# A loop of two experts per turn, with fixed weight slots, in place of an unrolled ring of weight loads

## The chip, the cores and the metric

The kernel runs on one core of a Trainium2 chip. The metric is the device time of one execution in microseconds; the median of three runs stands for a kernel. A profiled execution gives the trace that is read here. The engines are TensorE (PE), VectorE (DVE), ScalarE (ACT), GpSimd (POOL) and SyncE (SP, which issues the DMAs).

## The reference, cut to what matters

Two transformer blocks work on 256 tokens of width 1024. The second block ends in a mixture of 32 experts, of which each token uses four:

```python
logits = (hf @ w_router + b_router).astype(jnp.float32)
top_val, top_idx = lax.top_k(logits, TOP_K)
gates = jax.nn.softmax(top_val, axis=-1)
...
hh = xb @ w1[e] + b1[e]
return swiglu_clamped(hh) @ w2[e] + b2[e]
...
out = jnp.einsum('tk,tkd->td', gates.astype(y.dtype), y)
```

All is float32. w1 of one expert has 1024 x 2048 values (8 MB), w2 has 1024 x 1024 (4 MB), so the 32 experts' weights are 384 MB, each read once.

## The kernel before, in words

Up to about 530 us the kernel computes the first block, the second block's attention and the routing. Then the experts' phase begins. The experts are taken in an order that is made on the chip (the table `passes`): two experts first, then pairs of a light and a heavy one, so that the odd turns are the heavy ones. An expert's tokens are worked off 32 at a time, and one such portion is a pass. Turn j (the j-th expert in that order) therefore has a number of passes that is known only at run time, and TensorE, VectorE and ScalarE each read from `passes` the first pass and the number of passes of a turn, and run an inner loop over them.

A turn has an up half and a down half. An up pass (`up_pass`, L1333; its matmuls L1306 in `up1`) multiplies the tokens by w1, gathers the next pass's tokens (L1264) and turns the hidden values (L1346). A down pass (`down_pass`, L1349; its matmuls L1325 in `down1`) scatters the earlier result (L1296) and multiplies by w2. TensorE's order is ups 0, downs 0, ups 1, and then, for j from 2 to 31, ups j and downs j-1, and downs 31 at the end. In the kernel before, that is a Python loop, so TensorE's code is written out for all turns; the code of VectorE (L2568) and ScalarE (L1947) already is a loop of 15 iterations of two experts.

Weights come in pieces of 2 MB (128 partitions of 16 KB): pieces 0 to 3 of a turn are w1, 4 and 5 are w2. There are 11 slots for them in SBUF, 8 of them side by side in `low`, 3 in `high_part`. `EXPERT_PIECES` lists all 192 pieces in the order in which TensorE uses them, and piece n goes to slot n % 11. SP loads the first 11 pieces before the routing is known (it knows turns 0 and 1 in advance) and then runs through the rest of the list (L448 on): for piece n it waits until the piece that held the slot, n - 11, was used in the last pass of its turn (`released`, L441 on), and issues the load. The semaphores that tell of use are `wused` (up pieces 0 to 2, three per pass), `w1` (up piece 3), `w2_half` (down piece 4) and `w2` (down piece 5). From piece 72 on, two neighbouring pieces of one matrix that fall into neighbouring slots in `low` are loaded together with one DMA of 4 MB (`DOUBLE`, `expert_pieces`, L405); there are 36 of them. The last piece of all comes in two halves of 1 MB. TensorE waits in `loader` (L1385) on the slot's semaphore for a constant, worked out by Python.

All weight loads go through SP's one queue, in program order; TensorE reaches a piece only after its load has landed.

## Time and profile before

| what | value |
|---|---|
| median of three runs | 1447.84 us (1447.49 to 1448.01) |
| profiled execution | 1447.14 us, span 1445.4 us |
| TensorE matmul busy | 1310.7 us (91%) |
| VectorE, ScalarE busy | 533.5 us, 398.5 us |
| mean granted TensorE clock | 0.981 |
| DMA in all | 508.46 MB, mean 352 GB/s |
| instruction fetch, queue q8 | 75 packets, 1.23 MB |
| instruction fetch, queue q14 | 19 packets, 0.16 MB |
| weight loads by SP | 36 of 4 MB, 119 of 2 MB, 2 of 1 MB |

Times in the trace count from the span's start. The span is 1.7 us shorter than the device time. The matmul rows of L1306 (64 to a pass) and L1325 (64 to a pass) tell the passes of each turn: turns 0 to 31 have 1, 1, 1, 3, 1, 4, 1, 2, 1, 2, 1, 3, 1, 2, 1, 2, 1, 3, 1, 2, 1, 2, 1, 3, 1, 2, 1, 2, 1, 3, 1 and 1 passes, 53 in all. The experts' phase begins at 534 us with ups 0; the last weights land at 1433.1 us.

### The profile page before, as it was taken

The page shows a single profiled execution, that of the slowest core. Times are in us where ns is not written, and L with a number is a line of the kernel's source. Part 1 is how long each engine was busy: PE and PEld are TensorE (multiplying, and loading weights), DVE is VectorE, ACT ScalarE, POOL GpSimd, SP SyncE. Part 2 cuts the span into 40 slices and gives each one's busy share as a digit, 9 for nine tenths or more (in the row PEclk, how much of TensorE's full clock was granted, in tenths as well). Part 3 has the DMA queues.
Part 4 walks back from the last instruction along what each step waited for, and adds up shares of the span by engine and source line. Part 5 has one row for each costly group of instructions (what it writes and reads, how often), then busy time and mean ns, then how long its engine had stood idle before and what let it go on. Part 6 is the DMA issues. An engine that isn't in the chain of part 4 may idle for free.

```text
span 1445.4 us, 32784 instructions
## 1 busy us (share of the span) xinstructions
PE 1310.7 (91%) x13192; PEld 792.7 (55%) x13192; DVE 533.5 (37%) x1082; ACT 398.5 (28%) x742; POOL 0.2 (0%) x4
## 2 busy tenths in 40 slices
PE   9999999999999998999999899786997879978896
PEld 8998679998688663343444344232443334433343
DVE  6833677885597762212121122111221212111122
ACT  6734445553455641111111111010110101111112
POOL 0000000000000000000000000000000000000000
PEclk9999999999999999999999999999999999999999
DMA  9431985455773599999999999999999999999995
GB/s 366 176 118 59 397 337 197 189 193 194 269 316 114 219 394 432 426 426 428 427 428 427 426 429 431 433 426 427 436 425 427 432 428 428 433 426 429 435 423 245
DMA packets 31342, 508.46 MB, mean 352 GB/s; under 512 B 3504, under 2 KB 3632, under 8 KB 4912
## 3 DMA queue, kind: packets, MB, share of 16 engines
q1 hardware_dynamic: 31248, 507.08, 83.9%
q8 instruction: 75, 1.23, 0.3%
q14 instruction: 19, 0.16, 0.0%
HBM read 506.02 MB, written 1.05 MB: 351 GB/s over the span
## 4 chain that ended last, share of the span: by engine, by line
PE 63%; DMA 22%; DVE 6%; ACT 4%; issue 3%; SPq 0%; DVEq 0%; ACTq 0%
PE acc L1306 21%; DMA low<-in_w 15%; PE acc L535 9%; PE acc L1325 8%; DMA high_part<-in_w 5%; PE acc L1296 3%; PE acc L1264 3%; PE acc L998 2%; PE acc L573 2%; DMA low<-in_stream 2%; PE acc L1271 1%; PE acc L574 1%; DVE w_lo L1506 1%; ACT high_part L1925 1%; PE acc L1346 1%
## 5 line engine op out<-in xcount | busy, mean ns | idle before, releaser
L1306 PE MATMUL acc<-low,high_part 128*32 128x512 f32 x2384 | 290.3, 617 | 51.0 <-DMA low<-in_w 38.6
L2519 DVE TENSOR_SCALAR high_part<-acc 128x256 f32<-128x256 f32 x53 | 22.5, 424 | 505.9 <-PE acc L1306 505.9
L1306 PEld LDWEIGHTS acc<-low,high_part 128*32 128x32 f32 x2384 | 86.8, 113 | 212.5 <-issue 160.6
L1325 PE MATMUL acc<-low,high_part 128*32 128x256 f32 x2624 | 152.6, 383 | 8.2 <-DMA low<-in_w 8.2
L1923 ACT ACTIVATE high_part<-high_part 128x256 f32<-128x256 f32 x53 | 22.1, 417 | 470.5 <-DVE high_part L2519 470.5
L1506 DVE TENSOR_TENSOR w_lo<-low,w_hi 128x4096 fp32r<-128x4096 f32 (+1 forms) x30 | 130.5, 4352 | 35.7 <-ACT w_hi L1500 35.3
L1306 PE MATMUL acc<-high_part 128*32 128x512 f32 x1008 | 121.3, 608 | 12.5 <-DMA high_part<-in_w 9.1
L1325 PEld LDWEIGHTS acc<-low,high_part 128*32 128x32 f32 x2624 | 82.4, 110 | 71.9 <-issue 18.2
L1500 ACT ACTIVATE w_hi<-low 128x4096 fp32r<-128x4096 f32 (+1 forms) x28 | 99.8, 3569 | 56.4 <-DMA low<-in_stream 50.7
L1296 PE MATMUL acc<-high_part 32*128 32x256 f32 x864 | 77.1, 425 | 14.9 <-ACT high_part L1940 11.6
L535 PE MATMUL acc<-x_hi,w_hi 128*128 128x256 f32 x352 | 85.5, 284 | 0.8 <-DVE x_lo L1534 0.7
L535 PE MATMUL acc<-x_lo,w_hi 128*128 128x256 f32 x352 | 85.0, 283 | 0.0
L1306 PEld LDWEIGHTS acc<-high_part 128*32 128x32 f32 x1008 | 37.1, 111 | 80.4 <-issue 64.4
L2558 DVE COPY high_part<-high_part 128x256 f32 x53 | 15.6, 294 | 164.4 <-PE acc L1296 164.4
L1940 ACT ACTIVATE high_part<-acc 128x256 f32<-128x256 f32 x53 | 20.3, 383 | 179.7 <-PE acc L1325 179.7
L535 PEld LDWEIGHTS acc<-x_hi,w_hi 128*128 128x128 f32 x352 | 67.5, 192 | 1.7 <-issue 0.9
L535 PEld LDWEIGHTS acc<-x_lo,w_hi 128*128 128x128 f32 x352 | 67.5, 192 | 0.0
L1264 PE MATMUL acc<-high_part 128*32 128x256 f32 x864 | 58.9, 387 | 0.0
L1296 PEld LDWEIGHTS acc<-high_part 32*128 32x128 f32 x864 | 34.6, 183 | 42.3 <-ACT high_part L1940 22.6
L1264 PEld LDWEIGHTS acc<-high_part 128*32 128x32 f32 x864 | 32.7, 113 | 39.7 <-issue 32.7
L1271 PE MATMUL acc<-high_part 128*128 128x128 f32 x108 | 23.6, 300 | 26.8 <-ACT high_part L1925 26.4
L1325 PE MATMUL acc<-high_part 128*32 128x256 f32 x768 | 44.9, 381 | 0.9 <-DMA high_part<-in_w 0.9
(499 smaller groups left out, 1803.0 us busy)
## 6 DMA issues: line engine op xcount, KB each, us to landing
low<-in_w SPq DMA_DIRECT2D x36, 4096.0 KB, 36.2
low<-in_w SPq DMA_DIRECT2D x68, 2048.0 KB, 28.6
high_part<-in_w SPq DMA_DIRECT2D x51, 2048.0 KB, 33.4
low<-in_stream SPq DMA_DIRECT2D x41, 2048.0 KB, 8.1
high_part<-in_stream SPq DMA_DIRECT2D x4, 2048.0 KB, 12.1
high_part<-in_natb SPq DMA_DIRECT2D x1, 2048.0 KB, 13.5
low<-in_w SPq DMA_DIRECT2D x2, 1024.0 KB, 41.3
high_part<-in_rows SPq DMA_DIRECT2D x1, 1536.0 KB, 14.1
```

Source lines behind the costliest of these rows:

```text
L535: return nc.tensor.matmul(o, w[:, k, cols], x[:, k, :], **flags)
L573: return nc.tensor.matmul(o, w[:, k, cols], x[:, k, :], skip_group_check=True, **flags)
L998: last = mm(bank(2 * t + h), g[:, k, 128 * t:128 * t + 128], wh[:, o:o + 512], start=(k == 0 and g is gh), stop=False)
L1264: last = mm(flat[32 * q:32 * q + 32, 3072:3328], SEL[:, t, :], rows[:, t, 256 * q:256 * q + 256], start=(t == 0), stop=(t == T - 1))
L1271: last = nc.tensor.transpose(flat[:, 3584 + 128 * b:3584 + 128 * b + 128], GS[:, 128 * b:128 * b + 128], ident)
L1296: last = mm(flat[:, o:o + 256], SGT[r, 128 * t:128 * t + 128], YS[r, :], start=False, stop=False, skip_group_check=True)
L1306: last = mm(flat[32 * q:32 * q + 32, 2048:2560], XG[:, b, 32 * kk:32 * kk + 32], wp[:, 2048 * b + 512 * q:2048 * b + 512 * q + 512], start ...
L1325: last = mm(flat[32 * q:32 * q + 32, 2816:3072], AT[:, 128 * (c % 2) + 32 * (c // 2):128 * (c % 2) + 32 * (c // 2) + 32], wp[:, 1024 * (c ...
L1500: eng.activation(HI[i % 2][:, 0:w], slot[:, 0:w], ACT.Copy).then_inc(S("hi_act"), 1)
L1506: v.tensor_tensor(LO[s][:, 0:w], ring[:, s, 0:w], HI[i % 2][:, 0:w].bitcast(F32), ALU.subtract).then_inc(S("lo_ready"), 1)
L1923: f(SIG, GLU, ACT.Sigmoid, scale=1.702).then_inc(S("sig"), 1)
L2519: ts(GLU, flat[:, 2048:2304], 7.0, None, ALU.min).then_inc(S("glu"), 1)
```

## The change

The 32 turns are no longer written out on TensorE and SP. TensorE runs a loop of 15 iterations of two experts, like VectorE and ScalarE before, and SP one of 14; the first turns and the ends stand outside. TensorE's order of work is the same.

For that, a piece's slot must not depend on the turn but only on whether the turn is even or odd. `expert_slot` gives even turns slots 0 to 3 for the up pieces and slot 10 for piece 4, odd turns slots 4 to 7 and slot 8, and piece 5 of every turn slot 9. A load therefore waits for another piece than before: pieces 0 to 4 of turn j for the same piece of turn j-2, piece 5 for piece 5 of turn j-1. SP issues the loads in the order in which these slots come free: up pieces of turn j+2, piece 5 of turn j, piece 4 of turn j+1, and so on. All loads are of one piece, except that the last piece still comes in two halves. Table entries are read at an index that is computed from the loop's counter, and TensorE's wait for a slot is for a computed count. TensorE reads the passes of an odd turn a second time, before its downs.

The first 11 loads are the same pieces as before, in part in another order and in other slots (piece 4 of turn 0 instead of piece 4 of turn 1 is the one loaded far ahead into slot 10).

```diff
@@ -48,21 +48,14 @@
 NPMAX = 64
 NE = 32
 
-EXPERT_PIECES = [(0, r) for r in range(6)] + [(1, r) for r in range(5)]
-for _j in range(2, NE):
-    EXPERT_PIECES += [(_j, r) for r in range(4)] + [(_j - 1, r) for r in ((5,) if _j == 2 else (4, 5))]
-EXPERT_PIECES += [(NE - 1, 4), (NE - 1, 5)]
-PLACE = {_piece: _n for _n, _piece in enumerate(EXPERT_PIECES)}
-assert len(PLACE) == 6 * NE
-DOUBLE = {_n for _n, (_j, _r) in enumerate(EXPERT_PIECES) if _r % 2 == 0 and EXPERT_PIECES[_n + 1] == (_j, _r + 1)
-          and _n % NSLOT < NLOW - 1 and 6 * NSLOT + 6 <= _n < 6 * NE - 4}
-ARRIVAL, _loads = {}, {}
-for _n in range(6 * NE):
-    if _n - 1 in DOUBLE:
-        ARRIVAL[_n] = ARRIVAL[_n - 1]
-    else:
-        _loads[_n % NSLOT] = _loads.get(_n % NSLOT, 0) + 1
-        ARRIVAL[_n] = (_n % NSLOT, _loads[_n % NSLOT])
+NAHEAD = 2
+
+
+def expert_slot(odd, r):
+
+    return 4 * odd + r if r < 4 else 9 if r == 5 else (10, 8)[odd]
+
+
 
 CO, _at = {}, 0
 for _n, _w in (("ident", P), ("ones", P), ("slot", P), ("before", P), ("count", NPMAX),
@@ -385,81 +378,90 @@
             for piece_ in (("in2", 4), ("in2", 3), ("out", 0)):
                 load(N_OF[piece_])
             sp.wait_ge(S("ada"), SIDE[-1] + 1)
-            sp.dma_start(slot_of(NSLOT - 1), w2[1:2, :, 0:NPIECE].rearrange("a p n -> (a p) n")).then_inc(S(f"slot{NSLOT - 1}_loaded"), 16)
+            sp.dma_start(slot_of(NSLOT - 1), w2[0:1, :, 0:NPIECE].rearrange("a p n -> (a p) n")).then_inc(S(f"slot{NSLOT - 1}_loaded"), 16)
             for piece_ in (("in2", 5), ("out", 1)):
                 load(N_OF[piece_])
 
-            def expert_piece(e, n):
-
-                r = EXPERT_PIECES[n][1]
-                if n == 6 * NE - 1:
-                    for signal, c in ((f"slot{n % NSLOT}_loaded", 0), ("last_half", NPIECE // 2)):
-                        sp.dma_start(slot_of(n)[:, c:c + NPIECE // 2],
-                                     w2[bass.ds(1 * e, 1), :, NPIECE + c:NPIECE + c + NPIECE // 2].rearrange("a p n -> (a p) n"))\
-                          .then_inc(S(signal), 16)
-                    return
+            def expert_piece(e, odd, r):
+
+                s = expert_slot(odd, r)
                 half = slice(NPIECE * (r % 2), NPIECE * (r % 2) + NPIECE)
                 src = w1[bass.ds(2 * e + r // 2, 1), :, half] if r < 4 else w2[bass.ds(1 * e, 1), :, half]
-                sp.dma_start(slot_of(n), src.rearrange("a p n -> (a p) n"))\
-                  .then_inc(S(f"slot{n % NSLOT}_loaded"), 16)
-
-            def expert_pieces(e, n):
-
-                r, s = EXPERT_PIECES[n][1], n % NSLOT
-                src = w1[bass.ds(2 * e + r // 2, 1)] if r < 4 else w2[bass.ds(1 * e, 1)]
-                sp.dma_start(at(NPIECE * s, 2 * NPIECE), src.rearrange("a p n -> (a p) n"))\
-                  .then_inc(S(f"slot{s}_loaded"), 16)
+                sp.dma_start(slot_of(s), src.rearrange("a p n -> (a p) n")).then_inc(S(f"slot{s}_loaded"), 16)
+
+            def last_piece(e):
+
+                s = expert_slot(1, 5)
+                for signal, c in ((f"slot{s}_loaded", 0), ("last_half", NPIECE // 2)):
+                    sp.dma_start(slot_of(s)[:, c:c + NPIECE // 2],
+                                 w2[bass.ds(1 * e, 1), :, NPIECE + c:NPIECE + c + NPIECE // 2].rearrange("a p n -> (a p) n"))\
+                      .then_inc(S(signal), 16)
 
             sp.wait_ge(*used(N_OF["in2", 5]))
-            expert_piece(0, 2)
-            expert_piece(1, 7)
+            expert_piece(0, 0, 2)
+            expert_piece(1, 1, 3)
             sp.wait_ge(S("sc_in"), 16)
-            expert_piece(0, 4)
+            expert_piece(1, 1, 0)
             sp.dma_start(B2, b2).then_inc(S("b_in"), 16)
             sp.wait_ge(*used(N_OF["out", 0]))
-            expert_piece(0, 1)
-            expert_piece(1, 6)
+            expert_piece(0, 0, 1)
+            expert_piece(1, 1, 2)
             sp.wait_ge(S("nat_ov"), 4)
-            expert_piece(0, 5)
+            expert_piece(1, 1, 1)
             sp.wait_ge(*used(N_OF["out", 1]))
-            expert_piece(0, 0)
-            expert_piece(0, 3)
+            expert_piece(0, 0, 0)
+            expert_piece(0, 0, 3)
             sp.wait_ge(S("logits"), 1)
-            expert_piece(1, NLOW + 1)
+            expert_piece(0, 0, 5)
             sp.wait_ge(S("h2r"), T)
-            expert_piece(1, NLOW)
+            expert_piece(1, 1, 4)
             sp.wait_ge(*step("cum_in"))
 
             def expert_in_turn(j):
 
-                return sp.value_load(passes[0:1, 72 + j:73 + j], min_val=0, max_val=NE - 1)
+                return sp.value_load(passes[0:1, bass.ds(j + 72, 1)], min_val=0, max_val=NE - 1)
 
             def last_pass(j):
 
-                return sp.value_load(passes[0:1, 72 + NE + j:73 + NE + j], min_val=0, max_val=NPMAX - 1)
-
-            def released(last, r):
-
-                if r < 3:
+                return sp.value_load(passes[0:1, bass.ds(j + 72 + NE, 1)], min_val=0, max_val=NPMAX - 1)
+
+            def up_pieces(j, odd):
+
+                last, e = last_pass(j - NAHEAD), expert_in_turn(j)
+                for r in range(3):
                     sp.wait_ge(S("wused"), 3 * last + r + 1)
-                else:
-                    sp.wait_ge(S(("w1", "w2_half", "w2")[r - 3]), last + 1)
-
-            of_last, of_expert = None, None
-            for n in range(NSLOT, 6 * NE):
-                if n - 1 in DOUBLE:
-                    continue
-                j, r = EXPERT_PIECES[n + 1 - NSLOT if n in DOUBLE else n - NSLOT]
-                if of_last != j:
-                    last, of_last = last_pass(j), j
-                turn = EXPERT_PIECES[n][0]
-                if of_expert != turn:
-                    e, of_expert = expert_in_turn(turn), turn
-                released(last, r)
-                if n in DOUBLE:
-                    expert_pieces(e, n)
-                else:
-                    expert_piece(e, n)
+                    expert_piece(e, odd, r)
+                sp.wait_ge(S("w1"), last + 1)
+                expert_piece(e, odd, 3)
+
+            def down_piece_4(j, odd):
+
+                last, e = last_pass(j - NAHEAD), expert_in_turn(j)
+                sp.wait_ge(S("w2_half"), last + 1)
+                expert_piece(e, odd, 4)
+
+            def down_piece_5(j, odd):
+
+                last, e = last_pass(j - 1), expert_in_turn(j)
+                sp.wait_ge(S("w2"), last + 1)
+                expert_piece(e, odd, 5)
+
+            up_pieces(2, 0)
+            down_piece_5(1, 1)
+            down_piece_4(2, 0)
+            up_pieces(3, 1)
+            with sp.Fori(1, NE // 2 - 1) as i:
+                up_pieces(2 * i + 2, 0)
+                down_piece_5(2 * i, 0)
+                down_piece_4(2 * i + 1, 1)
+                up_pieces(2 * i + 3, 1)
+                down_piece_5(2 * i + 1, 1)
+                down_piece_4(2 * i + 2, 0)
+            down_piece_5(NE - 2, 0)
+            down_piece_4(NE - 1, 1)
+            last, e = last_pass(NE - 2), expert_in_turn(NE - 1)
+            sp.wait_ge(S("w2"), last + 1)
+            last_piece(e)
             for t in range(T):
                 sp.wait_ge(S("x5"), t + 1)
                 sp.dma_start(out[:, 1024 * t:1024 * t + 1024], X[:, t, :]).then_inc(S("stored"), 16)
@@ -1382,48 +1384,50 @@
             pe.wait_ge(S("b1_parts"), B1PARTS)
             pe.wait_ge(*step("cum_in"))
 
-            def loader(j):
+            def loader(half_j, odd):
 
                 def loaded(r):
-                    n = PLACE[j, r]
-                    s, count = ARRIVAL[n]
-                    pe.wait_ge(S(f"slot{s}_loaded"), 16 * (slot_base[s] + count))
-                    return slot_of(n)
+                    s = expert_slot(odd, r)
+                    loads = half_j + 1 if r < 5 else 2 * half_j + odd + 1
+                    pe.wait_ge(S(f"slot{s}_loaded"), 16 * loads + 16 * slot_base[s])
+                    return slot_of(s)
 
                 return loaded
 
             def passes_of(j):
 
-                return (pe.value_load(passes[0:1, j:j + 1], min_val=0, max_val=NPMAX - 1),
-                        pe.value_load(passes[0:1, j + NE:j + NE + 1], min_val=1, max_val=MAXPASS))
-
-            def ups(j, first, turns):
+                return (pe.value_load(passes[0:1, bass.ds(j, 1)], min_val=0, max_val=NPMAX - 1),
+                        pe.value_load(passes[0:1, bass.ds(j + NE, 1)], min_val=1, max_val=MAXPASS))
+
+            def ups(half_j, odd, first, turns):
 
                 with pe.Fori(0, turns) as r:
-                    up_pass(first + r, loader(j))
+                    up_pass(first + r, loader(half_j, odd))
 
             def last_half():
 
                 keep_busy(4, 2, NLASTING)
                 pe.wait_ge(S("last_half"), 16)
 
-            def downs(j, first, turns, made):
+            def downs(half_j, odd, first, turns, made, half=None):
 
                 with pe.Fori(0, turns) as r:
-                    down_pass(first + r, made, loader(j), last_half if j == NE - 1 else None)
+                    down_pass(first + r, made, loader(half_j, odd), half)
 
             first, turns = passes_of(0)
-            ups(0, first, turns)
+            ups(0, 0, first, turns)
             gates()
-            downs(0, first, turns, first + turns)
-            first, turns = passes_of(1)
-            ups(1, first, turns)
-            for j in range(2, NE):
-                next_first, next_turns = passes_of(j)
-                ups(j, next_first, next_turns)
-                downs(j - 1, first, turns, next_first + next_turns)
-                first, turns = next_first, next_turns
-            downs(NE - 1, first, turns, first + turns)
+            downs(0, 0, first, turns, first + turns)
+            ups(0, 1, *passes_of(1))
+            with pe.Fori(0, NE // 2 - 1) as i:
+                first, turns = passes_of(2 * i + 2)
+                ups(i + 1, 0, first, turns)
+                downs(i, 1, *passes_of(2 * i + 1), first + turns)
+                next_first, next_turns = passes_of(2 * i + 3)
+                ups(i + 1, 1, next_first, next_turns)
+                downs(i + 1, 0, first, turns, next_first + next_turns)
+            first, turns = passes_of(NE - 1)
+            downs(NE // 2 - 1, 1, first, turns, first + turns, last_half)
             n_passes = pe.value_load(passes[0:1, 64:65], min_val=NE, max_val=NPMAX - 1)
             pe.wait_ge(S("y_in"), n_passes + 1)
             pe.wait_ge(S("sgt_in"), n_passes + 1)
```

## Rows read from the trace of the kernel before

**Rows 1.** The page's part 2, 40 slices of 36.1 us

```profile
DMA  9431985455773599999999999999999999999995
GB/s 366 176 118 59 397 337 197 189 193 194 269 316 114 219 394 432 426 426 428 427 428 427 426 429 431 433 426 427 436 425 427 432 428 428 433 426 429 435 423 245
```

**Rows 2.** View by stretches, the experts' phase (length, then busy times)

```profile
540.00:1430.00 890.00, 777.07 (x8954) 334.05 (x8950) 157.17 (x531) 122.88 (x318) 0.00 (x0) 0.98 1.00 427
```

**Rows 3.** TensorE's waits: us in total, times, longest us

```profile
PE acc L1306 <- DMA low<-in_w: 38.6, 13, 5.8
...
PE acc L1325 <- DMA low<-in_w: 8.2, 5, 2.1
```

**Rows 4.** SP's timeline, three loads, each with its DMA row

```profile
538.40 0.36 SPq L403 DMA_DIRECT2D low<-in_w  x1
low<-in_w SPq DMA_DIRECT2D x1, 2048.0 KB, 7.2
...
614.79 0.33 SPq L403 DMA_DIRECT2D high_part<-in_w  x1
high_part<-in_w SPq DMA_DIRECT2D x1, 2048.0 KB, 30.2
...
643.47 0.33 SPq L403 DMA_DIRECT2D low<-in_w  x1
low<-in_w SPq DMA_DIRECT2D x1, 2048.0 KB, 35.8
```

**Rows 5.** TensorE's timeline, downs 3, ups 5 (first, last); an SP issue

```profile
627.96 3.66 PE L1325 MATMUL acc<-low,high_part 128*32 128x256 f32 x64
...
639.61 3.66 PE L1325 MATMUL acc<-low,high_part 128*32 128x256 f32 x64
...
643.69 1.07 PE L1306 MATMUL acc<-low,high_part 128*32 128x512 f32 x8 [0.42 <-issue]
...
672.66 1.07 PE L1306 MATMUL acc<-low,high_part 128*32 128x512 f32 x8
...
674.99 0.33 SPq L403 DMA_DIRECT2D low<-in_w  x1
```

**Rows 6.** View by stretches, after two waits (clock third from end)

```profile
941.30:943.90 2.60, 2.60 (x16) 0.63 (x20) 0.00 (x0) 0.00 (x0) 0.00 (x0) 0.50 1.00 429
...
999.80:1005.00 5.20, 5.20 (x28) 1.24 (x32) 0.00 (x0) 0.00 (x0) 0.00 (x0) 0.50 0.96 413
```

**Rows 7.** TensorE's timeline: the first matmuls of turn 2

```profile
565.07 1.91 PE L1306 MATMUL acc<-low,high_part 128*32 128x512 f32 x8 [1.45 <-issue]
```

**Rows 8.** TensorE's timeline, downs 29 (first, last of three); SP's last load

```profile
1395.80 3.66 PE L1325 MATMUL acc<-low,high_part 128*32 128x256 f32 x64
...
1407.44 3.66 PE L1325 MATMUL acc<-low,high_part 128*32 128x256 f32 x64
...
1390.81 1.21 SPq L397 DMA_DIRECT2D low<-in_w  x1
low<-in_w SPq DMA_DIRECT2D x1, 1024.0 KB, 42.3
```

**Rows 9.** DMA queue of 600 to 800 us, then of 900 to 1100 us

```profile
q1 hardware_dynamic: 5853, 85.25, 100.3%
...
q1 hardware_dynamic: 4076, 85.72, 100.2%
```

**Rows 10.** q8 in 540 to 1430 us; queues in 272 to 318 us; stretches

```profile
q8 instruction: 44, 0.72, 0.3%
...
q1 hardware_dynamic: 576, 8.39, 47.9%
q14 instruction: 1, 0.01, 0.0%
...
272.00:318.00 46.00, 46.00 (x386) 46.00 (x385) 37.72 (x49) 22.43 (x24) 0.00 (x0) 1.00 0.48 183
...
745.70:760.75 15.05, 14.32 (x170) 6.37 (x170) 2.53 (x8) 2.03 (x6) 0.00 (x0) 1.00 1.00 425
```

## The prediction

> **What bounds the kernel now.** First the two lines by slices. From slice 14 on (about 506 us) the DMA line holds 9, and from the next one the rate stays near 428 GB/s, until the last slice [rows 1]. The view by stretches says the same of the experts' phase, 540 to 1430 us: DMA share 1.00, TensorE busy 777 of 890 us [rows 2]. Then TensorE's waits: it stands for weights, 18 waits of up to 5.8 us and 46.8 us in all in the two rows shown [rows 3]. So the phase lasts as long as 192 pieces of 2 MB take to arrive, and the reader is to see that what counts is whether the queue ever runs empty. Before, it does not: SP issues each load as soon as its slot comes free, and the loads then wait some 30 us for their turn [rows 4].
>
> In what follows turn j is the j-th expert in order; pieces 0 to 3 of it are its up weights, 4 and 5 its down weights; "5(3)" is piece 5 of turn 3. Durations: two landings seven loads apart are at 614.79 + 30.2 = 645.0 and 643.47 + 35.8 = 679.3, so a load takes 4.9 us in a full queue; one issued into a nearly empty queue took 7.2, so first bytes come 2.3 us after the issue [rows 4]. A down pass follows the last by (639.61 - 627.96) / 2 = 5.8 us, and half of its 3.66 us of weight matmuls is 1.8. An up pass takes (672.66 - 643.69) / 3 = 9.66 us; its first slot's reload is issued 674.99 - 672.66 = 2.3 us after the pass begins; a new block of passes costs 0.4 us [rows 5].
>
> **What the change does to the order.** Both kernels have 11 slots and reload in SP's program order. In the ring that is the order of use, every slot reused 11 pieces later. After, pieces 0 to 4 are reused 12 pieces later, but all 32 pieces 5 share slot 9: 5(j) may load only when turn j-1's last down pass is over, and in SP's order it stands behind the four up pieces of turn j+2, which TensorE uses after it. Behind SP's new wait for slot 9 stand 4(j+1) and the up pieces of turn j+3, and TensorE waits for all of them. The number of loads issued by a given point of the work is the same; only 5(j) lands four places, 19.6 us, later. In a pair of short turns this costs nothing: TensorE waits at 5(j) instead of at the up pieces, and the queue still holds 5 loads. It costs where many passes follow the late piece before the next slot comes free.
>
> **Gap 1, turns 3 to 7.** Turn 3 has 3 passes, turn 5 has 4. 5(3) was the 17th load after the first eleven and becomes the 21st, which landed at 645.0 [rows 4]. TensorE reached it at 627.96 + 1.8 = 629.8 [rows 5], so it stands some 12 to 15 us. From 645.0: 1.8, two more down passes 11.6, then turn 5: 0.4, three up passes 29.0, 2.3 to the issue of turn 7's first piece = 690.1; first bytes 692.4. The last load that could be issued before it, the 28th, landed at 679.3 [rows 4]. In the kernel before, that slot's reload went out at 674.99 [rows 5], 4.3 us before the queue would have emptied. Gap: 13.1 us. After a wait of 5.8 us the granted clock was 0.50, 1.2 GHz, for a window of 2.6 us once and 5.2 us another time [rows 6], which costs 1.3 to 2.6 us of TensorE's time; I take 2.0 after each wait this long, 0 being the other end. Term: **15.1**.
>
> **Gap 2, turns 5 to 9.** First bytes of turn 7 at 694.4, then ten loads to 743.4. TensorE: rest of the up pass 7.4 from 692.1, down 4 6.2, ups 6 10.1, downs 5 0.4 + 23.2, and two register loads from the passes table, which now stand before each odd turn's downs. Two such loads exposed cost 1.45 instead of the usual 0.4 at the start of turn 2 [rows 7], so 1.4 at most for them and their index arithmetic, 0 if matmuls cover them. That is 740.8; 5(6) follows without a gap, 4(7) ends at 753.2; turn 7's first pass and the start of its second give first bytes of turn 9 at 740.8 + 0.4 + 9.7 + 2.3 + 2.3 = 755.5. Term: **2.3**.
>
> **The middle.** Turns 11, 17, 23 and 29 have 3 passes behind a turn of 2. From 5(9)'s landing to first bytes of turn 13: 1.8 + 5.8 + 0.4 + 19.3 + 2.3 + 2.3 = 31.9; the queue then holds 7 loads, 34.3. Margin 2.4, less 2.0 for the clock. Term 0; up to 3 in all if it is missed four times.
>
> **Gap 3, the end.** From 5(27)'s landing TensorE does 1.8 + 5.8, ups 29 (three passes, as its downs show [rows 8]) 29.4, down 28 6.2, ups 30 10.1, downs 29 0.4 + 1.4 + 17.4 = 72.5; issue and first bytes of 5(30) 2.5 more = 75.0. The queue holds 13 loads, 63.7. Gap 11.3, with the clock **13.3**. Then 5(31) waits for down 30: downs 29 ended 2.5 before first bytes of 5(30), so 10.1 + 6.2 + 2.5 - 2.5 = 16.3 against two loads, 9.8: **6.5**. Before, the last piece was issued at 1390.81 and landed 42.3 us later [rows 8], far ahead of need. What follows the last landing (12.3 us to the end of the span) does not change.
>
> **Single loads.** 36 loads of 4 MB become 72 of 2 MB. The queue moved 85.25 MB in 200 us of single loads and 85.72 MB in 200 us with 26 of 42 pieces in pairs [rows 9]. On 151 MB that is 2.0 us, or 3.2 if all were pairs: **2.6**. The extra issues lie on SP, which waits anyway.
>
> **Instruction fetch.** From the first landing of the phase, 538.40 + 7.2 = 545.6 [rows 4], to the last at 1433.1 are 887.5 us; 180 loads at 4.897 (34.28 / 7, unrounded) less 2.6 are 878.9. 8.6 us are left over, and in that stretch the instruction queue q8 moved 44 blocks on the same engines [rows 10]. I read them as the price of TensorE's unrolled code. Would the loop fetch less? The kernel already has a TensorE loop, L980: its second iteration, 272 to 318 us, repeats 386 matmuls and 385 weight loads, keeps TensorE busy 46.00 of 46.00 us, and q8 does not appear in its DMA table [rows 10]. The new body is no longer: one up and one down pass are 170 matmuls [rows 10], two of each 340. So fetches should end after the loop's first iteration: a gain of 8.6 x 36 / 44 = **7.0**; ends 0 and 8.6.
> The Trainium skill's page "Runtime: NRT & Kernel Launch", section "Instruction fetch mechanics", speaks against the change: fetch is sequential, and a taken branch to code outside a two-page window stalls for a fetch, so unrolled code is preferred. By it the sum would be about 1496 (second rival); the row of L980 shows no such stall.
>
> **The sum.** 15.1 + 2.3 + 13.3 + 6.5 = 37.2 of empty queue, + 2.6 - 7.0 = 32.8. The profiled execution took 1447.1 us, the runs' median is 0.7 above it: 1447.8 + 32.8 = 1480.6, say **1481**. With every unknown at its low end (clock 0, register loads 0, fetch 8.6, doubles 2.0): 37.2 - 4.0 - 2.8 + 2.0 - 8.6 = 23.8, 1472. At its high end (clock 2.6, middle 3, fetch 0, 3.2): 37.2 + 1.2 + 3 + 3.2 = 44.6, 1492.
>
> **Rivals.** (1) The queue never empties, and only fetch and load size count: 1447.8 - 7.0 + 2.6 = 1443. This decides if 5(3) lands before about 631, so that turn 5's up pieces are released when they were; that needs it at place 18 or earlier in the order. For it: a DMA share of 1.00 throughout and 30 us of queue. Against it: the order in the diff is plain, and at 674.99 the old queue had only 4.3 us left. (2) The loop's back edge stalls TensorE for a fetch. Price from 0 (L980) to about 4 us (first bytes in an empty queue 2.3, more behind a full one). One back edge lies on gap 2's path (before ups 6) and one on gap 3's (before ups 30): 8, and the 7.0 of fetch is not won: 1481 + 15 = 1496. (3) The change does not shorten fetching (blocks are fetched again in each iteration, in time): 1481 + 7 = 1488. (4) SP is late with its loads, since each group now reads two registers with computed indices. SP does this before its wait, with 5 or more loads queued, so nothing; within the range.
>
> **Chances.** Forecast 0.68, rival 2 0.10, rival 3 0.12, rival 1 0.08, no change by cancelling terms 0.02. The range runs from 1468 (a gap smaller by a few us) to 1496 and leaves out rival 1. A measurement of this kernel tells 0.2% (3 us) from no change; so faster 0.08, same 0.02, slower 0.90.
>
> **What would show it.** Right: the DMA line drops below 1.00 at about 680 to 692 and in the last 60 us only; TensorE's waits move from L1306 to L1325 behind slot 9; the last landing is issued less than 10 us before it lands; q8 blocks in the phase fall from 44 to about 8; SP shows no 4 MB load. Wrong: DMA share 1.00 between 675 and 700 (rival 1), TensorE idle some us at each second block of ups with nothing to wait for (rival 2), or more than 30 q8 blocks (rival 3).

## The result and the profile after

The changed kernel takes 1486.7 us in the median (1484.9 to 1487.9) against 1447.9; the ratio is 1.0267, 95% interval 1.0249 to 1.0285, so about 38.7 us slower. The prediction was 1481, range 1468 to 1496.

The two lines by slices first (the page's part 2, 40 slices of 37.2 us), to be set against [rows 1].

```profile
DMA  8432995445861899995999999999999999999975
GB/s 356 171 115 69 390 365 189 170 177 197 327 261 58 355 414 426 428 428 209 429 407 430 429 424 430 427 429 429 396 430 429 426 430 426 428 430 427 403 306 198
```

The line of 9s now has a hole in slice 18 (669 to 706 us, 209 GB/s), and it falls off in the last two slices, where before only the last did. Where does the queue run empty? SP's timeline, three loads and the last pair, each with its row of the DMA view (KB, us from issue to landing), set against [rows 4, 8]:

```profile
621.19 0.34 SPq L390 DMA_DIRECT2D high_part<-in_w  x1
high_part<-in_w SPq DMA_DIRECT2D x1, 2048.0 KB, 24.3
...
665.21 0.33 SPq L390 DMA_DIRECT2D high_part<-in_w  x1
high_part<-in_w SPq DMA_DIRECT2D x1, 2048.0 KB, 14.5
...
695.53 0.33 SPq L390 DMA_DIRECT2D low<-in_w  x1
low<-in_w SPq DMA_DIRECT2D x1, 2048.0 KB, 7.2
...
1466.76 0.86 SPq L396 DMA_DIRECT2D high_part<-in_w  x2
high_part<-in_w SPq DMA_DIRECT2D x2, 1024.0 KB, 5.6
```

The first is 5(3): landed at 621.19 + 24.3 = 645.5, where 645.0 was forecast. In the kernel before it landed at 603.74 + 21.7 = 625.4 (its rows stand below), so it comes 20.0 us later, where 19.6 was forecast. The second is the 28th load, landed at 679.7. The next one, the first piece of turn 7, is issued only at 695.5 and lands at 702.7: 23.0 us after the 28th, where a full queue would take 4.9. That is gap 1, 18.1 us. The last pair of halves is issued 7 us before it has landed; before, 42.3 us lay between [rows 8]. 5(3) in the kernel before:

```profile
603.74 0.33 SPq L403 DMA_DIRECT2D low<-in_w  x1
low<-in_w SPq DMA_DIRECT2D x1, 2048.0 KB, 21.7
```

What TensorE does meanwhile, from 5(3)'s landing to turn 5's fourth up pass (its timeline), and the granted clock there (view by stretches, clock third from the end):

```profile
645.50 3.64 PE L1327 MATMUL acc<-high_part 128*32 128x256 f32 x32 [6.99 <-DMA high_part<-in_w]
...
652.60 4.76 PE L1327 MATMUL acc<-high_part 128*32 128x256 f32 x64
...
659.53 3.66 PE L1327 MATMUL acc<-high_part 128*32 128x256 f32 x64
663.91 1.06 PE L1308 MATMUL acc<-low,high_part 128*32 128x512 f32 x8 [0.72 <-issue]
...
693.17 1.06 PE L1308 MATMUL acc<-low,high_part 128*32 128x512 f32 x8 [0.23 <-ACT high_part L1931]
```

```profile
645.40:650.00 4.60, 3.99 (x36) 1.74 (x40) 0.00 (x0) 0.38 (x1) 0.00 (x0) 0.50 1.02 435
650.00:654.90 4.90, 4.90 (x42) 2.12 (x42) 0.90 (x3) 0.38 (x1) 0.00 (x0) 0.50 1.00 428
654.90:660.00 5.10, 4.59 (x76) 2.24 (x72) 0.90 (x3) 0.65 (x2) 0.00 (x0) 1.00 1.00 427
```

TensorE starts from the piece in the moment it lands, and then runs for 9.4 us (645.5 to 654.9) at a granted clock of 0.50, 1.2 GHz. Everything after that hangs on it: two more down passes, three up passes, then the slot.

TensorE's waits from 538 us on (us in total, times, longest us), after:

```profile
PE acc L1327 <- DMA high_part<-in_w: 39.4, 8, 8.2
PE acc L1308 <- issue: 28.6, 31, 1.9
...
PE acc L1298 <- issue: 24.6, 15, 1.7
```

and of the kernel before, beside [rows 3], the two rows of the same kind and the other waits for weights:

```profile
PE acc L1306 <- issue: 11.9, 27, 1.5
...
PE acc L1306 <- DMA high_part<-in_w: 9.1, 5, 3.0
...
PE acc L1325 <- DMA high_part<-in_w: 0.9, 1, 0.9
...
PE acc L1296 <- issue: 0.5, 3, 0.2
```

The waits for weights moved from the up passes to the down passes, as forecast. But the sum of them fell, from 38.6 + 8.2 + 9.1 + 0.9 = 56.8 to 39.4, and the waits of kind issue (register reads, starts of loops) rose from 12.4 to 53.2. Read by waits alone, the loss of 38.7 would seem to be TensorE's loop overhead, which grew by 40.8. The experiments show that at most a small part of it is.

Instruction fetch (DMA view; packets, MB, share), 540 to 1475 us and then 640 to 1475 us, where q1 is the only row:

```profile
q8 instruction: 5, 0.08, 0.0%
...
q1 hardware_dynamic: 23301, 337.16, 95.3%
```

q8 moves five blocks in the whole phase, the last at 622.2 us, as the loop's second iteration begins, and none after that, against 44 [rows 10].

### The profile page after: what moved, and what is told of

Same layout as the page of the kernel before. It is cut to its first block, busy times and chain, and to the rows that moved or that the text cites. A ratio compares the mean times of both kernels' runs of the same rounds, so it can differ in the third digit from the quotient of the medians.

```text
span 1486.1 us, 33595 instructions
## 1 busy us (share of the span) xinstructions
PE 1325.4 (89%) x13192; PEld 782.4 (53%) x13193; DVE 534.9 (36%) x1082; ACT 398.3 (27%) x742; POOL 0.2 (0%) x4
## 4 chain that ended last, share of the span: by engine, by line
PE 70%; DMA 13%; DVE 6%; issue 5%; ACT 5%; SPq 0%; DVEq 0%; ACTq 0%
PE acc L1308 22%; PE acc L1327 13%; DMA high_part<-in_w 11%; PE acc L537 8%; PE acc L1298 5%; PE acc L1266 3%; DMA low<-in_stream 2%; PE acc L1000 2%; PE acc L575 2%; PE acc L1273 1%; PE acc L576 1%; DVE w_lo L1510 1%; PE acc L1360 1%; PE acc L1348 1%; ACT high_part L1929 1%
## 5 line engine op out<-in xcount | busy, mean ns | idle before, releaser
L1308 PE MATMUL acc<-low,high_part 128*32 128x512 f32 x3392 | 386.5, 595 | 34.6 <-issue 29.4
L1327 PE MATMUL acc<-high_part 128*32 128x256 f32 x3392 | 218.3, 412 | 39.4 <-DMA high_part<-in_w 39.4
L1308 PEld LDWEIGHTS acc<-low,high_part 128*32 128x32 f32 x3392 | 110.0, 110 | 262.7 <-issue 257.9
L2523 DVE TENSOR_SCALAR high_part<-acc 128x256 f32<-128x256 f32 x53 | 22.5, 425 | 462.4 <-PE acc L1308 462.4
L1327 PEld LDWEIGHTS acc<-high_part 128*32 128x32 f32 x3392 | 109.6, 118 | 142.1 <-DMA high_part<-in_w 44.2
L1510 DVE TENSOR_TENSOR w_lo<-low,w_hi 128x4096 fp32r<-128x4096 f32 (+1 forms) x30 | 130.5, 4353 | 38.4 <-ACT w_hi L1504 38.1
L1298 PE MATMUL acc<-high_part 32*128 32x256 f32 x864 | 86.2, 471 | 38.1 <-issue 24.6
L537 PE MATMUL acc<-x_hi,w_hi 128*128 128x256 f32 x352 | 85.5, 284 | 1.3 <-DVE x_lo L1538 0.7
L1944 ACT ACTIVATE high_part<-acc 128x256 f32<-128x256 f32 x53 | 20.3, 383 | 232.0 <-PE acc L1327 232.0
L1298 PEld LDWEIGHTS acc<-high_part 32*128 32x128 f32 x864 | 38.0, 201 | 69.0 <-issue 43.6
L1266 PE MATMUL acc<-high_part 128*32 128x256 f32 x864 | 56.9, 379 | 0.0
L1942 ACT ACTIVATE high_part<-acc 128x256 f32<-128x256 f32 x53 | 20.3, 383 | 122.9 <-PE acc L1298 122.9
L1266 PEld LDWEIGHTS acc<-high_part 128*32 128x32 f32 x864 | 29.3, 110 | 39.7 <-issue 31.0
L537 PE MATMUL acc<-x_hi,w_lo 128*128 128x256 f32 x352 | 44.1, 283 | 0.0
L575 PE MATMUL acc<-x_hi,w_hi 128*128 128x256 f32 x176 | 43.9, 289 | 0.0
## 6 DMA issues: line engine op xcount, KB each, us to landing
high_part<-in_stream SPq DMA_DIRECT2D x4, 2048.0 KB, 12.2
high_part<-in_natb SPq DMA_DIRECT2D x1, 2048.0 KB, 14.7
```

What stands on the lines that cost most here:

```text
L537: return nc.tensor.matmul(o, w[:, k, cols], x[:, k, :], **flags)
L575: return nc.tensor.matmul(o, w[:, k, cols], x[:, k, :], skip_group_check=True, **flags)
L1266: last = mm(flat[32 * q:32 * q + 32, 3072:3328], SEL[:, t, :], rows[:, t, 256 * q:256 * q + 256], start=(t == 0), stop=(t == T - 1))
L1298: last = mm(flat[:, o:o + 256], SGT[r, 128 * t:128 * t + 128], YS[r, :], start=False, stop=False, skip_group_check=True)
L1308: last = mm(flat[32 * q:32 * q + 32, 2048:2560], XG[:, b, 32 * kk:32 * kk + 32], wp[:, 2048 * b + 512 * q:2048 * b + 512 * q + 512], start ...
L1327: last = mm(flat[32 * q:32 * q + 32, 2816:3072], AT[:, 128 * (c % 2) + 32 * (c // 2):128 * (c % 2) + 32 * (c // 2) + 32], wp[:, 1024 * (c ...
```

## The experiments

Two theories first. A (the prediction's): piece 5 comes four places too late in SP's queue, and what follows it on TensorE keeps the slots occupied until the queue is empty. B: TensorE's loop costs 40 us of reads and loop starts. Ratios are to the kernel before, run in the same series. "Queue empty" is the time without a running packet from the phase's first to its last landing, in stretches of 0.4 us or more; "weights" and "issue" are TensorE's waits from 538 us on; "q8" counts instruction blocks from 540 us to the last landing. All but the ratio come from one profiled execution of each kernel.

| kernel | ratio (95%) | queue empty, us | weights, us | issue, us | q8 |
|---|---|---|---|---|---|
| before | 1 | 0 | 56.8 | 12.4 | 45 |
| after | 1.0267 (1.0249 to 1.0285) | 38.1 | 39.4 | 53.2 | 5 |
| 1 TensorE written out | 1.0293 (1.0264 to 1.0322) | 26.6 | 71.9 | 34.3 | 45 |
| 2 slots of the last pieces | 1.0258 (1.0238 to 1.0278) | 18.0 | 40.8 | 51.3 | 7 |
| 3 ScalarE issues piece 5 | 1.0142 (1.0123 to 1.0161) | 14.7 | 18.1 | 52.1 | 5 |
| 4 pieces 4, 5 far ahead | 1.4382 (1.4358 to 1.4406) | 587 | 537.5 | 24.4 | 5 |
| 5 reads at the loop's head | 1.0273 (1.0246 to 1.0299) | 35.3 | 42.9 | 51.5 | 5 |
| 6 = 3 and 5 | 1.0134 (1.0117 to 1.0151) | 20.1 | 30.1 | 51.3 | 5 |
| 7 before, single loads | 1.0015 (1.0006 to 1.0025) | 0 | 53.5 | 13.9 | 45 |
| 8 before, reads twice | 1.0061 (1.0043 to 1.0080) | 0 | 32.4 | 33.7 | 45 |
| 9 piece 5 two places earlier | 1.0168 (1.0151 to 1.0185) | 22.5 | 25.1 | 53.1 | 6 |
| 10 = 3, reads beside matmuls | 1.0117 (1.0100 to 1.0134) | 15.5 | 64.0 | 18.0 | 5 |
| 11 ring, piece 5 four places later | 1.0387 (1.0370 to 1.0404) | 25.6 | 90.6 | 13.4 | 43 |
| 12 = 10 and 2 | 1.0096 (1.0079 to 1.0113) | 8.8 | 64.2 | 17.5 | 8 |

**1. TensorE written out, slots as changed**

```diff
-            with pe.Fori(0, NE // 2 - 1) as i:
+            for i in range(NE // 2 - 1):
```

> The loop on TensorE is written out again for all 32 turns; slots, SP's loop and the order of the loads stay as in the changed kernel. Theory (shared slot 9 empties the queue): the gaps stay, 45.1 us less some 3 us of index arithmetic in them; the instruction queue moves its some 44 blocks again in the phase, which costs about 7: 1486.7 - 3 + 7 = 1491 us, range 1486 to 1495, and the 29th load is again issued some 15 us after the 28th has landed. Rival (back edges and register loads of the loop are the loss): most of the loss goes, 1448 to 1460. Rival (the loop saves no fetch): 1480 to 1486.

1486.7 us, no different from the loop. TensorE's waits from 538 us on, and q8 in 540 to 1475 us:

```profile
PE acc L1327 <- DMA high_part<-in_w: 67.0, 13, 9.5
...
PE acc L1298 <- issue: 21.3, 15, 1.5
PE acc L1308 <- issue: 13.0, 31, 1.4
PE acc L1308 <- DMA low<-in_w: 4.9, 2, 3.0
```

```profile
q8 instruction: 45, 0.74, 0.3%
```

19 us of issue waits went, 32 us of waits for weights came. The first reading of B falls: loop overhead that is taken away comes back as waiting for piece 5. The queue was empty for 26.6 us and not 38.1 (the 29th load was issued 11.3 us after the 28th had landed, where some 15 were expected), and the fetch came back, so that the way from the first landing to the last hardly changed, 925.1 us against 927.5. Because the fetch came back at the same time, this run alone leaves room for some us of loop overhead in the loss; run 10 asks again.

**2. Other slots for the last three pieces**

```diff
+            sp.wait_ge(S("wused"), 3 * last + 1)
+            expert_piece(e, 0, 5, 0)
...
+            moved.update({(0, 5): 0, (1, 4): 1, (1, 5): 2})
+            two_turns(NE // 2 - 2)
```

> Only the last three pieces get other slots: piece 5 of turn 30 goes to slot 0, piece 4 of turn 31 to slot 1, piece 5 of turn 31 to slot 2, which ups 30 set free; TensorE's last iteration stands outside the loop for that. Theory: the two gaps at the end (14.2 and 5.7 us) go, the gap after turn 5 and the small ones stay; written-out code of one iteration brings some 9 blocks of fetch back (1.7 us): 1486.7 - 19.9 + 1.7 = 1468.5, range 1463 to 1473. Rival (the loss is spread over the loop's iterations): within 5 us of 1486.7. Rival (TensorE is the bound at the end, so the waits only move): 1478 to 1487.

A miss: 1482.2 us, where 1468.5 was expected; the ratio lies within the interval of the change's own. SP's last two loads, and a stretch behind their landing:

```profile
1423.81 0.85 SPq L396 DMA_DIRECT2D low<-in_w  x2
```

```profile
1452.00:1470.00 18.00, 16.32 (x216) 7.92 (x208) 3.49 (x11) 3.98 (x9) 0.00 (x0) 1.00 0.00 1
```

The gaps at the end did go, and the last weights landed at 1452.6, 21 us sooner. By the ratios 1.3 us were won, which is within the noise. TensorE is busy to the end (16.32 of 18 us with the queue empty): after the wait for 5(27), which ends near 1373 in both kernels, it has no long wait left. The third expectation, that TensorE is the bound there, held (the time fits the second one too; the stretch decides).

**3. ScalarE issues piece 5**

```diff
+                downs(2 * i + 1)
+                piece_5(2 * i + 2)
```

> Piece 5 of every turn keeps slot 9, but ScalarE issues it on its own queue, right after the last down pass of the turn before; SP issues the rest in the same order. Theory (the loss is that piece 5 lands behind the up pieces queued ahead of it): it is issued when it was, but shares the engines with SP's queue, so that it lands some 12 us after its issue and not 24; the first gap shrinks by 12 and the clock's share, the one before the end by 12, the small ones go, the one of the last piece (5.7) stays: about 45 - 33 = 12 us of gaps are left, 1454, range 1448 to 1462. Rival (what counts is when slot 9 comes free, not the place in the queue): within 5 us of 1486.7. Rival (a second queue slows the loads, or ScalarE is late): over 1490.

1465.6 us, ratio 1.0142: 18 us won, half of the loss, though less than expected (the time lies above the range of 1448 to 1462). Issues of 540 to 1445 us (KB, median us to landing):

```profile
low<-in_w SPq DMA_DIRECT2D x119, 2048.0 KB, 33.5
high_part<-in_w SPq DMA_DIRECT2D x30, 2048.0 KB, 34.0
high_part<-in_w ACTq DMA_DIRECT2D x30, 2048.0 KB, 13.7
```

Slot 9 comes free no sooner: 5(3) is issued at 623.1, 1.9 us later than in the changed kernel, but lands at 637.5, 8.0 us sooner, as it does not stand behind the up pieces. A rival that blames the slot's release alone falls. But it is still 12.1 us later than in the kernel before, where it was issued at 603.7 and landed at 625.4: this part comes from the shared slot, which is free only after downs 2. A gap of 6.8 us after turn 5, one of 3.1 and some at the end stay.

**4. Pieces 4 and 5 far ahead**

```diff
             with sp.Fori(1, NE // 2 - 1) as i:
+                down_piece_4(2 * i + 1, 1)
+                down_piece_5(2 * i + 1, 1)
                 up_pieces(2 * i + 2, 0)
```

> Same slots, but SP issues the loads in the order of use, as in the ring: pieces 4 and 5 of turn j ahead of the up pieces of turn j+2. Theory (it is the shared slot, not the order in the program, that costs): now SP's wait for slot 9 holds back four up pieces whose slots are long free, so the queue empties at nearly every turn with several passes: replayed, the last landing comes 10 us later than in the changed kernel, 1497, range 1488 to 1508. Rival (the order of the issues is the loss, the slots would do): 1450 to 1470.

2080.9 us. The edit put pieces 4 and 5 of turn j ahead of the up pieces of turn j+1, not j+2, so it is not the order that the expectation speaks of, and that order stays untried. What it does show is the price of the opposite order: SP waited 1269 us for down passes to end, with up pieces behind it in its program whose slots were free, and the queue was empty for 587 us.

**5 and 6. The odd turn's reads at the head of the iteration**, with SP's and with ScalarE's issue of piece 5

```diff
+                odd_first, odd_turns = passes_of(2 * i + 1)
                 first, turns = passes_of(2 * i + 2)
                 ups(i + 1, 0, first, turns)
-                downs(i, 1, *passes_of(2 * i + 1), first + turns)
+                downs(i, 1, odd_first, odd_turns, first + turns)
```

> The changed kernel, but TensorE reads the odd turn's two table entries at the head of the iteration, ahead of the even ups, and not right before the odd downs, where 15 such reads stood in the open for 24.6 us. Theory (the late piece 5 sets the pace, and TensorE's own overhead only fills the waits, as the written-out loop showed, which saved 19 us of such overhead and gave it back in waits for weights): 1475 to 1483, and the waits of the down passes for piece 5 grow by some 12 us. Rival (TensorE's own work with its overhead is the path): all 15 to 20 us are won, 1466 to 1472.

> Both together: ScalarE issues piece 5 on its own queue, and the odd turn's entries are read at the head of the iteration. Theory (with piece 5 landing 10 us sooner the waits for it are gone, 18 us of waits for weights are left, and TensorE's overhead is what remains): the 20 us that the earlier read saves are now won until the queue is the bound again: 1447.8 - 7 (fetch) + 2.6 (single loads) + some 8 of gaps = 1451, range 1447 to 1457. Rival (what remains after ScalarE's issue is the cost of the second queue): 1460 to 1467.

Both told nothing apart: 1487.4 us, above both of its ranges, and 1467.3, at the upper end of the rival's, with issue waits of 51.5 and 51.3. The reads cost the same at the new place, since no matmul covers them there either. Run 10 repeats the question with an edit that removes them.

**7. The kernel before with single loads**

```diff
+DOUBLE = set()
```

> The kernel before with its 36 loads of 4 MB issued as 72 of 2 MB, nothing else. The prediction's term: +2.6, from rates of the queue with and without pairs; range +1 to +4 over the kernel before. Rival (size of the load costs nothing): within 1 us.

Ratio 1.0015 (1.0006 to 1.0025): 2.2 us (0.9 to 3.6). The term is confirmed.

**8. The kernel before with the odd turns' entries read twice**

```diff
+                if j % 2 == 0:
+                    first, turns = passes_of(j - 1)
                 downs(j - 1, first, turns, next_first + next_turns)
```

> The kernel before with the ring, but TensorE reads the two table entries of each odd turn a second time right before its downs, as the changed kernel does: 15 reads of some 1.5 us in the open, 22 us of TensorE. Theory (the ring has 57 us of waits for weights, and the queue is never empty, so overhead on TensorE is filled into them): 0 to +3 over the kernel before. Rival (TensorE is the path there too): +15 to +22.

1454.2 us, 8.8 over the kernel before: between the two. The profiled execution, 1448.7 us, shows why it can be little:

```profile
PE acc L1306 <- DMA low<-in_w: 27.0, 8, 5.8
...
PE acc L1296 <- issue: 21.3, 15, 1.5
PE acc L1306 <- issue: 12.4, 29, 1.4
```

The waits for weights fell by 24.4 us in all (table), the reads took 21.3 of that, and the queue was never empty. The other executions, with up to 1458.2 us, have no trace; their mean granted clock was lower, 0.971 to 0.974 against 0.976 here and 0.977 to 0.984 in the kernel before. So overhead on TensorE was not free in the ring either: reads of 21 us cost 9 by the ratio.

**9. Piece 5 two places earlier**

```diff
                 up_pieces(2 * i + 2, 0)
                 down_piece_5(2 * i, 0)
                 down_piece_4(2 * i + 1, 1)
+                up_pieces(2 * i + 2, 0, False)
```

Here `up_pieces` loads pieces 0 and 1, and with the last argument False pieces 2 and 3; piece 4 of the next turn goes ahead with piece 5.

> Only SP's order: pieces 5 and 4 go ahead of the last two up pieces of the group, and not behind all four, so that each piece 5 is issued two places earlier; slot 9 stays shared, TensorE's code is the same. Theory (the loss is the four places that piece 5 lost): about half of what ScalarE's issue and the ring show together; replayed piece by piece, the last landing comes 18 us sooner than in the changed kernel: 1469, range 1464 to 1476. Rival (slot 9 itself: an earlier issue only makes SP wait longer with two up pieces behind it): within 4 us of 1486.7 or over it.

1471.4 us, ratio 1.0168, as A said. 5(3) with its DMA row:

```profile
622.27 0.34 SPq L390 DMA_DIRECT2D high_part<-in_w  x1
high_part<-in_w SPq DMA_DIRECT2D x1, 2048.0 KB, 14.7
```

Issued 1.1 us later than in the changed kernel, landed at 637.0, 8.5 us sooner. Two of the four places, with nothing changed on TensorE, give back 14 of 39 us.

**10. ScalarE issues piece 5, the reads stand beside matmuls**

```diff
+                    if reads is not None and kk in (1, 3):
+                        reads(kk // 2)
...
+                ups(i + 1, 0, first, turns, reader(2 * i + 1, odd_p))
+                downs(i, 1, *odd_p, first + turns, None, reader(2 * i + 3, next_p))
```

> ScalarE issues piece 5, and TensorE reads the table entries of the odd turns inside the pass before, between two blocks of weight matmuls, one at a time. The reads that stood in the open (24.6 us ahead of the odd downs, and part of 28.6 ahead of the ups) then run beside matmuls: the waits of kind issue fall from 52 to some 20 us. Theory (what is left after ScalarE's issue is TensorE's overhead, which lengthens the way from piece 5 to the next free slot): gaps of 14.7 us shrink to about 5, 1455, range 1449 to 1460. Rival (the late piece and the clock alone): 1462 to 1467.

1463.5 us; the rival held. TensorE's waits:

```profile
PE acc L1303 <- DMA low<-in_w: 52.9, 11, 7.2
...
PE acc L1303 <- issue: 18.0, 16, 1.9
```

34 us of overhead were removed (52.1 to 18.0), and 46 us of waits for weights took their place (18.1 to 64.0). So B is not the loss: some 4 of the 39 us are TensorE's overhead by the ratios (1.0142 to 1.0117), and as the intervals overlap it may be none or some 7.

**11. The ring, with piece 5 four places later**

```diff
+            order = list(range(NSLOT, 6 * NE))
+            for t in range(2, NE - 2):
+                n = PLACE[t, 5]
+                order.remove(n)
+                order.insert(order.index(PLACE[t + 2, 3]) + 1, n)
+            for n in order:
```

> The kernel before, with its ring of slots, its written-out code and single loads only, but with SP's list in the changed kernel's order: pieces 5 of turns 2 to 29 go four places back, behind the up pieces of the turn after the next. No slot is shared. Theory (the four places are the loss, the shared slot only forces them): the time of the changed slots with written-out code, 1486.7, range 1478 to 1492, with the queue empty for some 15 us at about 680 us and again at the end. Rival (the shared slot itself): within 5 us of the single-load ring's 1448.8.

1503.0 us, ratio 1.0387: order alone, in the kernel before's slots and code, loses more than the whole change. 5(3) with its DMA row, and the page's line by slices:

```profile
615.56 0.34 SPq L402 DMA_DIRECT2D low<-in_w  x1
low<-in_w SPq DMA_DIRECT2D x1, 2048.0 KB, 29.4
```

```profile
DMA  8432984454942899995899999999999999999992
```

No slot is shared, so 5(3) is issued 5.6 us sooner than in the changed kernel, and it lands at 645.0 all the same, within 0.5 us; the hole is in the same slice, 16.4 us of empty queue. The landing follows the place, not the issue. That it is some 14 us worse than run 1 (1.0387 against 1.0293), which has the same order and TensorE written out as well, was not expected. No run tried its cause, but the two traces show where it arises. At 5(3) they agree within 0.4 us (645.0 and 645.3); then the slots differ in what frees them. In the ring the last up piece of turn 8 takes the slot of piece 4 of turn 5 and is issued at 744.6, in the last of downs 5; in run 1 it takes the slot of the last up piece of turn 6 and is issued at 712.7. It lands at 752.3 against 744.9, and by 5(27) the lag is 15 us (TensorE's wait for it ends at 1389.3 against 1374.2). So 1.0387 is not the price of the four places alone; 5(3)'s landing is the cleaner evidence. The empty queue at the end did not come either: the last weights land at 1471.0, 29.2 us before the end, and after 1451.4 TensorE waits for none.

**12. Runs 10 and 2 together**

> The loop at its best: ScalarE issues piece 5, the odd turns' entries are read beside matmuls, and the last three pieces take slots that ups 30 set free. Theory: the 5.7 us gap at the end goes and, as TensorE now has 64 us of waits for weights and so is not the bound, the time goes with it, less 1.7 of fetch for the iteration that stands outside the loop: 1459, range 1455 to 1463; the gap after turn 5 (9.8 us) stays, so it does not beat the kernel before. Rival (TensorE is the bound at the end, as it was with the tail's slots alone): 1462 to 1466.

1461.4 us, ratio 1.0096, the best of the loops, and 14 us behind the kernel before. The last weights landed at 1441.9, 7.7 us sooner than in run 10, and the time fell by about 3 (1.0117 to 1.0096, overlapping): from the last landing to the end are 16.8 us and not 12.2, so TensorE binds there again, as in run 2. What makes up the 14 us was not taken apart; the queue is empty only once more, for 8.8 us after turn 5. No run points to a loop that beats the ring.

## Why the prediction was right, and where its sizes were off

- **The order (right).** "Only 5(j) lands four places, 19.6 us, later." It landed 20.0 us later. Runs 11, 9 and 3 show it one by one: the ring with the change's order lands 5(3) at the same time and is slower still, two places back win 14 us, another queue 18. The shared slot's part is that it holds the order back: ahead of its release SP can't issue, and run 4 shows what a wait there costs. With the place or the queue mended, 5(3) lands at 637, still 12 us later than before.
- **Gap 1 (15.1, measured 18.1).** The mis-sized step is the clock: "I take 2.0 after each wait this long". From the landing to the end of downs 3 TensorE took 659.53 + 3.66 - 645.46 = 17.7 us instead of 1.8 + 11.6 = 13.4, so 4.3; in run 1 the same way took 15.3, so 1.9. The rest is 0.3 for the block's start (0.72, not 0.4) and 0.3 for three up passes.
- **Gap 2 (2.3, measured 1.8)** stands.
- **The middle (0, "up to 3", measured 5.3).** The landings behind turns 11, 17, 23 and 29 came 0.9, 1.95, 0.2 and 2.2 us late. A margin of 0.4 us was taken as safe. From the landing of 5(9), 5(15), 5(21) and 5(27) to the end of their downs TensorE took 9.5, 11.2, 9.5 and 11.4 us instead of 7.6, so the clock cost 1.9 to 3.8 where 2.0 was taken, and block starts of 0.7 instead of 0.4 used up the rest.
- **Gap 3 and the end (13.3 + 6.5, measured 14.2 + 5.7).** The sum is right, but the opening sentence, that the phase lasts as long as the pieces take to arrive, does not hold there. It did not hold at the end of the kernel before either: its only wait for weights from 1375 us on is

```profile
PE acc L1325 <- DMA low<-in_w: 0.2, 1, 0.2
```

  From the landing of 5(27) on TensorE's own work sets the end (run 2): the empty queue is its consequence, and to fill it buys little. Pass against pass, the changed kernel is 35.9 us behind at the end of ups 29 (1412.4 against 1376.5) and 40.7 at the end of downs 31 (1475.0 against 1434.3). The last 5 us are block starts, the reads ahead of downs 29 with a slow stretch behind them, and 0.7 of waiting for the last piece.
- **Single loads (+2.6, run 7: 2.2)** stand.
- **Instruction fetch (-7.0).** From the first landing to the last are 927.5 us; less 180 loads at 4.895 and the gaps of 45.1, 1.3 are left, where before 8.6 were: 7.3 by this reckoning. The rate of a stretch without long gaps, 780 to 1400 us, says less; run 7, then run 3:

```profile
q1 hardware_dynamic: 18158, 264.40, 100.3%
q8 instruction: 30, 0.49, 0.3%
```

```profile
q1 hardware_dynamic: 15167, 220.96, 83.7%
q10 hardware_dynamic: 3059, 44.61, 16.9%
```

  With 30 blocks 264.40 MB came in, without any 265.57, a difference of 2.7 us at 428 GB/s, or 3.7 for the 40 blocks that the change saves; as run 3 loads over two queues, even that need not be fetch alone. The two reckonings give 3.7 and 7.3 us; which of them is right stays open.
- **The sum.** 18.1 + 1.8 + 5.3 + 14.2 + 5.7 = 45.1 of gaps, + 2.6 - 7.3 = 40.4, against 40.7 us more span in the two profiled executions. That is no test of the terms, as the 7.3 is what the others leave over; with 3.7 for the fetch the sum would be 44.0.
- **The rivals.** (1) The queue is empty for 38.1 us. (2) An even up block, which follows the back edge, starts 1.1 us after the downs and not some 4 (an odd one 0.7), and after 622.2 us no block is fetched. The rule of the Trainium skill's page "Runtime: NRT & Kernel Launch", section "Instruction fetch mechanics", that a taken branch out of a two-page window stalls for a fetch, would have given 1496 by that rival's prices; this loop shows no such stall. (3) q8 moves 5 blocks. (4) SP's reads stood behind no gap: the 29th load was issued 2.4 us after its up pass had begun, against 2.3 before.

## What to carry to other kernels

In a queue that is served in order and always full, a load's place sets its landing time (runs 9 and 11): when slots are fixed, look for the one piece whose slot comes free late, and count how many loads it falls behind. The sum of an engine's waits is no cost: here 34 us of overhead were removed and the time moved by some 4, because the engine then only waited longer for late pieces. Nor is overhead free where waits abound: in the ring, reads of 21 us cost 9 (run 8). And an empty queue near the end may be a consequence: ask whether the engine that uses the data still has idle time there.

## What was not expected of the hardware

- After a wait of 6.99 us at 5(3) the granted clock was 0.50 from 645.4 to 654.9; in run 1, at the same place and after a longer wait (8.81 us), it was back sooner. Run 1's stretches, and one of the changed kernel from before that wait:

```profile
645.30:650.00 4.70, 4.16 (x40) 1.70 (x40) 0.00 (x0) 0.38 (x1) 0.00 (x0) 0.62 1.02 436
650.00:656.00 6.00, 5.50 (x87) 2.86 (x83) 0.90 (x3) 0.77 (x2) 0.00 (x0) 1.00 1.01 429
```

```profile
634.40:637.80 3.40, 3.40 (x32) 1.55 (x36) 0.69 (x3) 0.38 (x1) 0.00 (x0) 0.50 1.02 434
```

  The price of one wait can thus differ by a factor of two at one place of the program: 4.3 us here, 1.9 in run 1. In the changed kernel the clock had been at 0.50 just before the wait too, behind the reads in the open; whether that made the later stretch longer stays open.
- A second queue overtakes: with SP's queue full, loads issued by ScalarE landed 13.7 us after their issue while SP's took 33.5, and the rate in all stayed at 428 GB/s (run 3, 780 to 1400 us).
- Two register reads of table entries cost TensorE 1.4 to 1.6 us in the open, whether the index is a constant (run 1: 21.3 / 15) or computed (24.6 / 15); between two blocks of weight matmuls they did not show (run 10).
